# Half of each pair's gather moved among the down products of the pair before it, and returned blocks in three places instead of five

**Profiler page.** The page is one execution under the profiler, slowest core; times in us unless marked ns, Lnnn a source line. Parts: engine busy times, 40 slices in busy tenths (PEclk is TensorE's granted clock), DMA queues, the critical chain, the costliest instruction groups (busy, mean ns, idle before and its releaser), DMA issues.

```text
span 880.8 us, 11276 instructions
## 1 busy us (share of the span) xinstructions
PE 849.5 (96%) x4152; PEld 527.1 (60%) x4152; DVE 362.2 (41%) x609; ACT 278.6 (32%) x420; POOL 45.7 (5%) x46
## 2 busy tenths in 40 slices
PE   6999999999999999999999999999999999999993
PEld 4778888888888888886435344353543534434331
DVE  6364664566566466764202131221313223132126
ACT  6574454554555465452004111011110111101104
POOL 1101130012002001000000000000000000000002
PEclk9999999999999999999999999999999999999997
DMA  9985557457445587858799999999999999999993
GB/s 335 385 293 178 195 175 247 145 175 236 159 146 189 190 303 268 333 163 316 293 424 375 390 421 420 418 420 419 421 421 420 422 421 419 423 421 420 422 418 136
DMA packets 67792, 281.28 MB, mean 319 GB/s; under 512 B 4752, under 2 KB 4912, under 8 KB 45104
## 3 DMA queue, kind: packets, MB, share of 16 engines
q1 hardware_dynamic: 66544, 276.63, 80.9%
q0 software_dynamic: 1216, 4.24, 1.6%
HBM read 278.70 MB, written 2.14 MB: 319 GB/s over the span
## 4 chain that ended last, share of the span: by engine, by line
PE 82%; DMA 8%; SPq 5%; DVE 2%; ACT 1%; issue 1%; DVEq 0%; ACTq 0%
PE bank L1518 22%; PE bank L1197 12%; PE bank L1199 12%; PE bank L1198 12%; PE bank L1550 10%; PE bank L1482 6%; DMA extra<-in_w_up 3%; DMA ring<-in_w_down 3%; DMA ring<-in_w_in 2%; SPq L423 2%; PE bank L1447 2%; PE bank L1448 1%; PE bank L1247 1%; SPq L430 1%; PE bank L1256 1%
## 5 line engine op out<-in xcount | busy, mean ns | idle before, releaser
L792 DVE TENSOR_TENSOR w_lo<-ring,w_hi 128x1024 fp32r<-128x1024 f32 x128 | 163.9, 1286 | 117.9 <-ACT w_hi L518 117.5
L518 ACT ACTIVATE w_hi<-ring 128x1024 fp32r<-128x1024 f32 x128 | 133.5, 1057 | 117.3 <-PE bank L1199 105.9
L1197 PE MATMUL bank<-w_hi,hT_hi 128*128 128x512 f32 x384 | 153.2, 399 | 5.6 <-DVE w_lo L792 5.6
L1199 PE MATMUL bank<-w_hi,hT_lo 128*128 128x512 f32 x384 | 150.4, 392 | 0.0
L1198 PE MATMUL bank<-w_lo,hT_hi 128*128 128x512 f32 x384 | 150.1, 391 | 0.0
L1518 PE MATMUL bank<-ring,xeT 128*64 128x512 f32 x384 | 86.5, 597 | 0.7 <-DMA ring<-in_w_up 0.7
L1197 PEld LDWEIGHTS bank<-w_hi,hT_hi 128*128 128x128 f32 x384 | 72.6, 189 | 21.8 <-issue 6.8
L1199 PEld LDWEIGHTS bank<-w_hi,hT_lo 128*128 128x128 f32 x384 | 72.4, 188 | 15.5
L1198 PEld LDWEIGHTS bank<-w_lo,hT_hi 128*128 128x128 f32 x384 | 72.6, 189 | 14.5
L1108 DVE TENSOR_TENSOR y_sum<-y_sum,bank 128x512 f32<-128x512 f32 x56 | 36.6, 684 | 77.4 <-PE bank L1448 77.0
L1482 PEld LDWEIGHTS bank<-pickD,x 128*128 128x128 f32 x496 | 57.1, 192 | 18.7 <-issue 18.7
(11 more groups left out here) (199 smaller groups left out, 820.6 us busy)
## 6 DMA issues: line engine op xcount, KB each, us to landing
ring<-in_w_in SPq DMA_DIRECT2D x47, 1024.0 KB, 5.2
ring<-in_w_gate SPq DMA_DIRECT2D x26, 1024.0 KB, 18.3
ring<-in_w_up SPq DMA_DIRECT2D x22, 1024.0 KB, 22.6
extra<-in_w_up SPq DMA_DIRECT2D x20, 1024.0 KB, 17.7
ring<-in_w_out SPq DMA_DIRECT2D x16, 1024.0 KB, 5.1
early_a<-in_w_gate SPq DMA_DIRECT2D x16, 1024.0 KB, 17.4
early_a<-in_w_up SPq DMA_DIRECT2D x16, 1024.0 KB, 24.2
ring<-in_w_down SPq DMA_DIRECT2D x16, 1024.0 KB, 22.6
```

Of the source, the lines that this page charges most:

```text
L518: nc.scalar.activation(w_hi[:, n % SPLITS, :], ring[:, at, cols], ACT.Copy).then_inc(halves_hi, 1)
L792: ins = nc.vector.tensor_tensor(w_lo[:, n % SPLITS, :], ring[:, at, cols], w_hi[:, n % SPLITS, :].bitcast(F32), ALU.subtract)
L1197: nc.tensor.matmul(dst, hi, rhs_of(rhs[0]), start=first, stop=False)
L1199: return nc.tensor.matmul(dst, lo, rhs_of(rhs[0]), start=False, stop=last)
```

**Starting point.**

- median of 3 runs: 883.56 us (881.93 to 883.57)
- the profiled execution: 882.62 us, span 880.8 us
- TensorE matmul busy: 849.5 us (96%)
- VectorE busy: 362.2 us (41%)
- ScalarE busy: 278.6 us (32%)
- read from HBM: 278.70 MB, mean 319 GB/s over the span
- expert stage: about 420 to 863 us of the span

**Reference program.**

```
h = rmsnorm(x, ffn_norm_g)                       # 256 tokens x 2048, float32
# 16 experts, each token goes to 2 of the 4 experts of its top group
hid = silu(einsum('td,edf->tef', t, w_gate)) * einsum('td,edf->tef', t, w_up)      # f = 512
y   = einsum('tef,efd->td', hid * combine[:, :, None], w_down)
x = x + y ;  return rmsnorm(x, final_norm_g)
```

**Patch.** On TensorE `gather(0)` and `gather(1)` for the next pair now stand behind the down products `k` = 1 and `k` = 2. This holds for the last pair as well, where no pair follows. Each waits until its bank has been added to `y_sum`. `gather(2)` and `gather(3)` stay ahead of the steps `j` = 1 and `j` = 2 of the gate. The blocks given back among the up products go from (0), (1), (2, 3), (4, 5) behind the four steps to none, (0, 1, 2, 3), none, (4, 5). VectorE moves the first two gathered blocks ahead of its four `y_lo` operations.

```diff
@@ VectorE, pair @@
-                for c in range(4):
+                def move(c, ahead=0):
+                    dve.wait_ge(g_full, 4 * (q + ahead) + c + 1)
+                    nc.vector.tensor_tensor(xeT[:, 4 * c:4 * c + 4, :], ...
+                for c in range(0 if first else 2, 4):
...
-                    dve.wait_ge(g_full, 4 * q + c + 1)
-                    nc.vector.tensor_tensor(xeT[:, 4 * c:4 * c + 4, :], ...
+                    move(c)
...
                 if meanwhile is not None:
                     meanwhile()
+                for c in range(2):
+                    move(c, 1)
                 for cb in range(4):
                     dve.wait_ge(y_moved_act, FREE + Y_BLOCKS * q + cb + 1)
@@ TensorE, pair @@
-                def gather(c):
+                def gather(c, ahead=0):
                     if c == 0:
-                        pe.wait_ge(pickD_ready, q + 1)
+                        pe.wait_ge(pickD_ready, q + 1 + ahead)
+                    if ahead:
+                        pe.wait_ge(scat_moved, SCATTERS * (q + 1) - 1 + c)
...
                 if at_once:
                     first_gather()
-                else:
-                    pe.wait_ge(scat_moved, SCATTERS * q)
-                    gather(0)
...
-                            for c in (((), (1, 2), (3,), ()) if at_once else ((1,), (2,), (3,), ()))[j]:
+                            for c in (((), (1, 2), (3,), ()) if at_once else ((), (2,), (3,), ()))[j]:
                                 gather(c)
...
                         if m == 1 and not at_once:
-                            for n in ((0,), (1,), (2, 3), (4, 5))[j]:
+                            for n in ((), (0, 1, 2, 3), (), (4, 5))[j]:
                                 give_back(n)
...
                         if k == KF - 1 and cb < 3:
                             last.then_inc(down_full, 1)
+                    if k in (1, 2):
+                        gather(k - 1, 1)
@@ TensorE, after the last pair @@
             pairs = passes * PAIRS
+            pe.wait_ge(g_moved, 4 * pairs + 2)
```

More of the change, by code:

```diff
@@ L1079, in pair @@
                 base = q * SLOTS_PAIR
-                for c in range(4):
+                def move(c, ahead=0):
+                    dve.wait_ge(g_full, 4 * (q + ahead) + c + 1)
+                    nc.vector.tensor_tensor(
+                        xeT[:, 4 * c:4 * c + 4, :],
+                        bank[GATHER_BANKS[c]][:, :].rearrange("p (k s) -> p k s", k=4),
+                        gT[:, 2 * KD + 4 * c:2 * KD + 4 * c + 4].unsqueeze(2).to_broadcast([P, 4, P]),
+                        ALU.mult).then_inc(g_moved, 1)
+                for c in range(0 if first else 2, 4):
                     if first and c == 0:
```

**Forecast.** The prediction took the weight loads to bound the expert stage and TensorE the tail: 0.65 + 1.98 = 2.6 us of useless gather in the last pair, added to 883.56, gives 886.2 us, range 884.4 to 888.5.

**After the run.** Run time stayed within half a per cent, up by 0.30%.

| | before | after |
|---|---|---|
| median of 14 runs each | 883.49 us (881.67 to 884.59) | 885.61 us (884.85 to 887.43) |
| ratio after / before | | 1.0030, 95% interval 1.0022 to 1.0037 |
| the profiled execution, its span | 882.62 us, 880.8 us | 886.64 us, 884.8 us |
| TensorE matmul busy, matmuls | 849.5 us, 4152 | 852.8 us, 4184 |
| first scatter behind the last down product starts | 862.95 us | 866.93 us |

The changed kernel is slower by 2.1 us in the medians and by 2.6 us in the means (883.26 and 885.90 us). The profiled execution is 4.0 us longer, and the two traces split that. 0.81 us stand ahead of the expert stage: the same two loads (`extra<-in_w_up`) are issued at 406.54 and 407.35 us.

What follows compares the result with a forecast made beforehand.

Steps and rivals of the forecast that it cites:

- the weights set the pace: Expert stage: weight loads at 422 GB/s bound it; TensorE uses up its lead and waits for weights from 776 us on.
- a pair needs less of TensorE than of the DMA engines: Each pair of the expert stage: its 24 weight slots take 59.6 us to load; TensorE needs less, no size given.
- slots come free 2 to 4 us later: Each pair: weight slots of k = 2 and k = 3 come free about 2 and 4 us later.
- the DMA engines would not run dry: Expert stage: with loads queued, the later release of slots was expected not to leave the DMA engines dry.
- the first 16 matmuls: Last pair, behind k = 1: partly fill the 1.32 us wait, push k = 2 from 855.93 to about 856.6, 0.65 us.
- the second 16: Last pair, ahead of k = 3: nothing hides these useless gather matmuls, so the end moves by 1.98 us.
- nothing is won ahead of the tail: Last pair's up products and blocks given back: still end on the same weight landings, so no gain there.
- The other way out that it named: Early expert stage: steadier slot release ends the stream some 3.5 us earlier, giving 882.7 us; faster by over 0.2%: chance 0.06.

**Why the prediction was right, and where a step of it missed.**

The main cause of the loss is the gather for a pair that doesn't exist: 32 matmuls between the last three down products, where the end of the kernel hangs on TensorE. They put 2.7 us on the time from the start of down product k = 1 of the last pair to the first scatter (14.72 us against 12.00). All four kernels that have them show 14.71 or 14.72 us; the three without them that have the same matmuls otherwise show 12.00 or 12.01. Added to the kernel before in its last pair alone, they made it 886.29 us, against 884.15 us for the same program without them (both with the last two pairs written out behind the loop, as was needed to treat the last pair by itself). The new order in that form, without the 32 matmuls, took 884.22 us, which is the old order's time.

- The prediction said that in the expert stage the weights set the pace, and TensorE waits for them in the last pairs. Right. They flow at 420 GB/s in the kernel after and at 421 to 422 before, and the last up and down products start on landings in both. The Trainium skill, page "DMA: Bandwidth & Descriptors", section "Measured", gives 425 GB/s for a 16 MB load on one core; the trace agrees, with 418 to 424 GB/s in windows of 25 us from 500 to 850 us.
- It said that a pair needs less of TensorE than of the DMA engines, and left open how much room that makes. Right: a pair takes TensorE 55.5 us where it doesn't wait, and 59.8 us at the pace of the weights in the last one. But over the stage the room is small, since the waits begin only near 776 us. With 1.79 us of matmuls added in each of seven pairs, 12.5 us in all, the kernel took 888.21 us, 5.0 more than before; some 7 us were hidden. The expectation that nearly all would be hidden failed: up to 776 us TensorE runs at its own pace, and all the waits behind that come to 7.1 us. A change of that size in the middle of the pairs would have been paid for in part.
- It said that slots come free 2 to 4 us later and that the DMA engines would not run dry. The first half is right, the second is the step that missed: from 465 to 470 us their share fell to 0.60, from 0.96, since four loads were issued at 467.06 instead of 464.11 us. It cost nothing that the runs show: the time from the stage's first loads to the last pair's k = 1 was 444.8 us on the mean of four traces in the new order and 444.9 on the mean of three in the old. The loads catch up a little later. The kernel before has weak stretches of its own (342 GB/s from 475 to 480 us, where the changed one has 423), and over the stage's first 100 us the mean rates are 366 to 369 GB/s in the old order and 365 to 368 in the new. So this part of the forecast (no time lost ahead of the tail) came out, but not for the reason given, and that is luck; why the old order is slower from 475 us on wasn't tried.
- It said that the first 16 matmuls hide in the wait for k = 2 except for 0.65 us, and that the second 16 cost all of 1.98 us: 2.6 us. Measured 0.59 and 2.13 us: 2.72. The first row of 16 took up the 1.32 us of waiting. The second costs 0.15 us more than its own 1.98, since the products no longer run on as one row of 32 (7.02 us) but as two of 16 (3.58 each).
- It held that nothing is won ahead of the tail. Right: new order without the useless matmuls 884.22 us, old order in the same form 884.15. With the blocks given back in the old places the changed kernel took 885.73 us instead of 885.61, so that half of the change is worth nothing in time either. On TensorE it does save: from pair to pair it is 55.13 us with the larger groups and 55.81 with the old ones, and 55.48 in the kernel before. The prediction had no term for this, and none was needed, since the saving goes into longer waits for weights (6.4 us in all, against 2.5 with the old places).
- The other way out that it named, a steadier release of slots that ends the stream 3.5 us sooner, did not happen; from the stage's first loads to the last pair's k = 1 it took 444.2 to 445.6 us in both orders.
- The predicted 886.2 us lies 0.6 above the median of 885.61. The loss it forecast was 2.6 us; it is 2.1 by the medians, 2.6 by the means and 2.7 by the ratio of 1.0030, whose interval of 1.0022 to 1.0037 is 1.9 to 3.3 us.

The Trainium skill, page "Perfetto Trace Analysis", section "Identifying the Most-Contended Engine", warns that the busy share of matmuls is a poor measure of how near TensorE is to its limit. This case bears it out in part: 96% busy came with some 7 us of room in the expert stage, and it was adding 12.5 us of matmuls that showed how much.

**What to carry to other kernels.**

When work for the next step is moved into the present one, look at the last step first: there it is work for nothing, and it stands where no later step can absorb it. Guard it, or place it where the last step waits anyway; here the wait of 1.3 us took most of the first half and none of the second. Where two engines are both near full, the slack between them isn't read from the rates of one window: sum the waits of the whole stage, or add a known amount of work and see how much of it shows. And time one step from start to start where the engine doesn't wait: that shows what a reordering does to the engine (here 0.35 us less a pair) even where the total hides it.

**What the runs showed that was not expected.**

- Writing the last two pairs out behind the loop made the kernel before slower by 1.1 us (884.15 against 883.05, ratio 1.0011, 1.0002 to 1.0020). In its trace the difference lies between the stage's first loads and the last pair's k = 1 (445.62 us against 444.41), as longer waits for weights: TensorE's pairs follow each other at 55.5 us as before, and SyncE issues its loads already 1.1 us late at 730 us (730.06 against 728.94), ahead of the written-out pairs, which TensorE reaches near 745 us. The same form with the 32 matmuls in the last pair had only 444.79 us there. So chance differences in the stream of weights are likelier than a cost of the form; it wasn't settled.
- A stretch in which the DMA engines stood partly idle (306 to 313 GB/s over 10 us instead of 386 to 410) left no mark on a stage that was bound by them at its end, in four kernels out of four; within 100 us of the stage's first loads both orders had moved the same within about 1%. In the kernel before, too, the rate from 475 to 500 us lay at 342 to 382 GB/s with a share of 0.96 to 1.00, against 420 later; what lowers it there wasn't tried.
